# P times V in whole fp32 on the two column halves of the array, in place of two fp32r parts on the whole array

## The chip, the cores and the metric

The kernel runs on one core of a Trainium2 chip. The metric is the device time of one execution in microseconds (us). Of the kernel before, three runs were taken: 3003.30, 3003.54 and 3003.59 us, median 3003.54 us.

## The reference

One layer of an encoder is applied to two sequences of 1024 tokens, width 1024, in float32. What matters here is its attention. A projection gives queries, keys and values for two mixers of 8 heads each. Mixer A (head width 64) attends with three dilated windows, merged by their softmax denominators; mixer B has low-rank queries and keys of width 64 + 32 and dense softmax. Both have values of width 64:

```python
sc = jnp.einsum('bqhd,bkhd->bhqk', qblk, k, preferred_element_type=jnp.float32) * scale
p = jax.nn.softmax(sc, axis=-1)
return jnp.einsum('bhqk,bkhd->bqhd', p.astype(v.dtype), v, preferred_element_type=jnp.float32)
```

The outputs of both mixers are normalised, joined, projected and added to the input; then come a gated MLP with a width-3 convolution, and a last normalisation.

## The kernel before

**Number formats.** Most products have their fp32 operands split in two fp32r parts, hi and lo: ACT writes hi (a rounding copy), DVE writes lo = value - hi, and TensorE adds hi*hi, hi*lo and lo*hi (`product`, line 446). Transposes on TensorE and the small product `osum` are in plain fp32.

**Order.** Every engine has its program written out by hand, with semaphores between them. For each of the two sequences (a loop `s`) there are four phases, each closed by all engines: phase 0 makes the projections, phase 1 is attention, phase 2 the output projection and the norm, phase 3 the MLP.

**Phase 0, values.** Values come out as 128 tokens by 512 columns (8 heads of 64), in blocks. `values_hi` (line 902, ACT) writes the hi part of a block to a slot, `values_lo` (line 1218, DVE) waits for it and writes the lo part beside it, so that a head has 128 columns, hi and lo. `write_out` (line 862, ACT's DMA queue) writes the slot to DRAM (`d_va`, `d_vb`), and `load_values` (line 335, SP's queue) reads one head's values back to `v2_a` or `v2_b`, with two buffers each.

**Phase 1, attention.** Heads follow one another, 8 of mixer A, then 8 of mixer B. A head `n` has 8 query tiles `t` of 128. For each one:

- PE, `scores` (line 588): queries times keys, two halves of 512 keys. Mixer A takes 2 passes a half, mixer B takes 3.
- DVE, `row_min` (line 1268): the row minimum of the negated scores (in mixer A with the window mask added).
- ACT, `prob_tile` (line 943): exp, and its row sum.
- PE, `step` (line 622): eight 128x128 transposes of the probabilities (line 630), four to PSUM bank 4 and four to bank 5, and then the scores of tile t + 3.
- ACT and DVE, `step` (lines 952 and 1293): for each of the two banks ACT casts it to `pt_hi`, and then DVE writes `pt_lo` = bank - `pt_hi`.

Two query tiles make a group `g` with 256 moving columns. `pv` (line 596) adds, over 8 key tiles, `v2` (128 columns stationary, hi and lo values) times `pt_hi` (line 606) and times `pt_lo` (line 608), to bank 6. It comes in halves of 4 key tiles: one half follows each `step`, so PE's order is transposes, scores, (`osum`), half of P times V, transposes and so on (`body`, line 641, with the table `BODY`). At the end of a group ACT evicts bank 6 to `ot` (`evict`, line 948). `osum` (line 613) transposes `ot` back with the stationary operand `ot` and the moving `stk`, two identities one upon the other, so that it adds the upper and the lower 64 rows of `ot`: the products with the hi values and with the lo values. DVE multiplies by the reciprocal row sum and writes `o`.

Bank 4 and bank 5 come free when DVE has written `pt_lo` (`s_ptlo`); `LO_CREDIT` presets that semaphore, so that PE's first waits pass.

Of the kernel before, what the change touches and what calls it, by code (L numbers as in the profile page):

```python
# [13 lines left out]
P = 128  # L14
# [49 lines left out]

LO_CREDIT = 2
EV_CREDIT = 4
# [3 lines left out]
def encoder_kernel(nc: bass.Bass, x_seqs, g_attn, w_in, g_q, w_uq, g_kv, w_ukv, g_out, w_o, g_ffn,  # L70
                   w_up, conv_wb, w_down, g_final, ident, stack_ident, cos_at, sin_at, cos_bt, sin_bt,
                   cos_b, sin_b, minus_log_count, out):
    with ExitStack() as ctx:
# [66 lines left out]
        d_ka = scratch("d_ka", (2, 2, HEADS * 32, S))  # L140
        d_va = scratch("d_va", (HEADS * P, NT * P))
        d_qn = scratch("d_qn", (2, HEADS * HA, S))
        d_qr = scratch("d_qr", (2, 2, HEADS * 16, S))
        d_kn = scratch("d_kn", (2, HEADS * HA, S))
        d_kr = scratch("d_kr", (2, ROT, S))
        d_vb = scratch("d_vb", (HEADS * P, NT * P))

        o = place("o", [P, NT, D], F32, R_O)
        pt_hi = [place(f"pt_hi{i}", [P, NT, 2 * P], F32R, R_Q + 16 * i) for i in range(2)]
        pt_lo = [place(f"pt_lo{i}", [P, NT, 2 * P], F32R, R_Q + 16 * i + 8) for i in range(2)]  # L150
        logc = place("logc", [P, MASK_W], F32, R_Q + 56)
# [5 lines left out]
        k2 = [place(f"k2{i}", [P, 2, S], F32R, R_C + 4 + 12 * i) for i in range(2)]  # L157
        v2_a = [place(f"v2a{i}", [P, NT, P], F32R, R_C + 24 + 4 * i) for i in range(2)]

        qb = [place(f"qb{i}", [P, 2, S], F32R, R_Q + 32 + 16 * i) for i in range(2)]  # L160
        kb = [place(f"kb{i}", [P, 2, S], F32R, R_Q + 40 + 16 * i) for i in range(2)]
        v2_b = [place(f"v2b{i}", [P, NT, P], F32R, R_X + 4 * i) for i in range(2)]

# [50 lines left out]
        s_sc, s_max, s_pr = sem("scores_ready"), sem("row_min"), sem("probs_ready")  # L214
        s_pt, s_pthi, s_ptlo = sem("probs_transposed"), sem("pt_hi_split"), sem("pt_lo_split")
        s_pv, s_ot, s_rden = sem("pv_ready"), sem("ot_evicted"), sem("rden_ready")
# [34 lines left out]
        def v_parts(i):  # L251
            return block_slot(i)[:].rearrange("p a n -> p (a n)").rearrange("p (h x) -> p h x", x=P)


        @block.sync
        def _(sp):
# [26 lines left out]
            with sp.Fori(0, N_SEQ) as s:  # L283
# [51 lines left out]
                def load_values(v2, d_v, h, landed):  # L335
                    sp.dma_start(v2[h % 2][:].rearrange("p t c -> p (t c)").bitcast(F32),
                                 d_v[h * P:(h + 1) * P, :]).then_inc(landed[h % 2], 16)
# [107 lines left out]
        def _(pe):  # L445
# [22 lines left out]
            with pe.Fori(0, N_SEQ) as s:  # L468
# [127 lines left out]
                def pv(mixer, e, n, h, g, half):  # L596

                    if half != 1:
                        pe.wait_ge(s_ptlo, n * 16 + 4 * g + 4 + LO_CREDIT)
                        if g == 0:  # L600
                            pe.wait_ge(mixer[3][e], (s * (HEADS // 2) + h + 1) * 16)
                        pe.wait_ge(s_ot, n * 4 + (g + ONE))
                    keys = range(NT) if half is None else range(half * NT // 2, (half + 1) * NT // 2)
                    v2 = mixer[1]
                    for k in keys:
                        pe.matmul(bank(6)[:, 0:2 * P], v2[e][:, k, :], pt_hi[g % 2][:, k, :],  # L606
                                  start=(k == 0), stop=False)
                        mm = pe.matmul(bank(6)[:, 0:2 * P], v2[e][:, k, :], pt_lo[g % 2][:, k, :],  # L608
                                       start=False, stop=(k == NT - 1))
                    if half != 0:  # L610
                        mm.then_inc(s_pv, 1)
# [10 lines left out]
                def step(mixer, nxt, e, n, h_next, t):  # L622

                    pe.wait_ge(s_pr, n * 8 + t + 1)
                    for hb in range(2):

                        pe.wait_ge(s_ptlo, n * 16 + 2 * t + hb - 1 + LO_CREDIT)
                        for k in range(4):
                            c = (4 * hb + k) * P
                            tr = pe.transpose(bank(4 + hb)[:, k * P:(k + 1) * P], prob[t % 2][:, c:c + P], idn[:])  # L630
                        tr.then_inc(s_pt, 1)
                    if t + 3 < NT or nxt:
                        pe.wait_ge(s_pr, n * 8 + t + 2)
                    if t + 3 < NT:
                        scores(mixer, e, t + 3)
                    elif nxt:
                        if t + 3 == NT:
                            nxt[2](1 - e, h_next)
                        scores(nxt, 1 - e, t + 3 - NT)
# [144 lines left out]
        def _(act):  # L784
# [33 lines left out]
            with act.Fori(0, N_SEQ) as s:  # L818
# [43 lines left out]
                def write_out(i):  # L862

                    if i < B_BLOCKS:
                        hf, j = i // B_HALF, i % B_HALF
                        tok = slice(hf * HALF, (hf + 1) * HALF)
                        rows = ROT if j == 10 else P
                        if j < 2:
                            d = d_qr[:, j, :, tok]
                        elif j < 10:  # L870
                            d = (d_qn if j < 6 else d_kn)[:, (j - 2) % 4 * P:((j - 2) % 4 + 1) * P, tok]
                        elif j == 10:
                            d = d_kr[:, :, tok]
                        else:
                            rows, d = None, (d_vb, 4 * hf + j - 11)
                    elif i < V0:
                        j = i - B_BLOCKS
                        u, hf, r = j // 4, j // 2 % 2, j % 2
                        rows = P
                        d = (d_qa, d_ka)[u % 2][:, r, u // 2 * P:(u // 2 + 1) * P, hf * HALF:(hf + 1) * HALF]  # L880
                    else:
                        rows, d = None, (d_va, i - V0)
                    await_(act, s_blo, s * BLOCKS + i + 1)
                    if rows is None:
                        to = d[0].rearrange("(h p) (t c) -> p h t c", p=P, c=P)[:, :, d[1], :]
                        act.dma_start(to, v_parts(i).bitcast(F32)).then_inc(s_sl[i % SLOTS], 16)
                    else:
                        act.dma_start(d.rearrange("a p n -> p a n"),  # L888
                                      block_slot(i)[0:rows].bitcast(F32)).then_inc(s_sl[i % SLOTS], 16)
# [11 lines left out]

                def values_hi(i, src):

                    slot_free(i)
                    act.wait_ge(s_blk, s * BLOCKS + i + 1)
                    act.copy(v_parts(i)[:, :, 0:HA], src.rearrange("p (h x) -> p h x", x=HA)).then_inc(s_bhi, 1)

# [7 lines left out]
                for hf in range(2):  # L915
# [7 lines left out]
                    for t in range(4):  # L923
                        values_hi(i + 11 + t, bank((i + 11 + t + 4) % SLOTS))
                    if hf == 0:
# [10 lines left out]
                for t in range(NT):  # L936
                    values_hi(V0 + t, bank(t % 4))
                write_out(BLOCKS - 2)
# [13 lines left out]
                def step(n, t):  # L952
                    for hb in range(2):
                        act.wait_ge(s_pt, n * 16 + 2 * t + hb + 1)
                        act.copy(pt_hi[t // 2 % 2][:, 4 * hb:4 * hb + 4, t % 2 * P:(t % 2 + 1) * P],  # L955
                                 bank(4 + hb).rearrange("p (k n) -> p k n", k=4)).then_inc(s_pthi, 1)

# [160 lines left out]
        def _(dve):  # L1118
# [27 lines left out]
            dve.memset(eps[:], EPS).then_inc(s_eps, 1)  # L1146
            for s_free, n in ((s_ptlo, LO_CREDIT), (s_evd, EV_CREDIT), (s_ya, YA_CREDIT), (s_mid, ONE), (s_ot, ONE),
                              (s_hlo, ONE), (s_phase, ONE), (s_out, ONE), *((s_sl[i], ONE) for i in range(SLOTS))):
# [14 lines left out]
            with dve.Fori(0, N_SEQ) as s:  # L1163
# [53 lines left out]

                def values_lo(i, src):

                    dve.wait_ge(s_bhi, s * BLOCKS + i + 1)  # L1220
                    dve.tensor_tensor(v_parts(i)[:, :, HA:P], src.rearrange("p (h x) -> p h x", x=HA),
                                      v_parts(i)[:, :, 0:HA].bitcast(F32), ALU.subtract).then_inc(s_blo, 1)

# [16 lines left out]
                for hf in range(2):  # L1240
# [7 lines left out]
                    for t in range(4):  # L1248
                        values_lo(i + 11 + t, bank((i + 11 + t + 4) % SLOTS))
                    if hf == 0:  # L1250
# [13 lines left out]
                for t in range(NT):  # L1264
                    values_lo(V0 + t, bank(t % 4))
                end(dve)
# [26 lines left out]
                def step(n, t):  # L1293
                    for hb in range(2):
                        dve.wait_ge(s_pthi, n * 16 + 2 * t + hb + 1)
                        dst = (slice(None), slice(4 * hb, 4 * hb + 4), slice(t % 2 * P, (t % 2 + 1) * P))
                        dve.tensor_tensor(pt_lo[t // 2 % 2][dst], bank(4 + hb).rearrange("p (k n) -> p k n", k=4),  # L1297
                                          pt_hi[t // 2 % 2][dst].bitcast(F32), ALU.subtract).then_inc(s_ptlo, 1)

# [252 lines left out]
```

## Time and profile before

| what | value |
|---|---|
| median of 3 runs | 3003.54 us (3003.30 to 3003.59) |
| span of the profiled execution, first to last instruction | 2999.1 us |
| mean granted TensorE clock | 0.992 of full speed |
| busy: PE, DVE, ACT | 2916.8, 1767.3, 1236.1 us |
| DMA, mean rate | 85 GB/s |

The page gives the profiled execution's span, and no other time of it; the 4.4 us between that and the median lie before the first and after the last instruction. A record of PE lasts longer than the time to the next one's start, because matmuls are pipelined: what PE pays for one is read from start to start. PEld is the load of the stationary operand, which overlaps PE.

### The profile page before, as it was taken

The page shows a single profiled execution, that of the slowest core. Times are in us where ns is not written, and L with a number is a line of the kernel's source. Part 1 is how long each engine was busy: PE and PEld are TensorE (multiplying, and loading weights), DVE is VectorE, ACT ScalarE, POOL GpSimd, SP SyncE. Part 2 cuts the span into 40 slices and gives each one's busy share as a digit, 9 for nine tenths or more (in the row PEclk, how much of TensorE's full clock was granted, in tenths as well). Part 3 has the DMA queues.
Part 4 walks back from the last instruction along what each step waited for, and adds up shares of the span by engine and source line. Part 5 has one row for each costly group of instructions (what it writes and reads, how often), then busy time and mean ns, then how long its engine had stood idle before and what let it go on. Part 6 is the DMA issues. An engine that isn't in the chain of part 4 may idle for free.

```text
span 2999.1 us, 44433 instructions
## 1 busy us (share of the span) xinstructions
PE 2916.8 (97%) x16032; PEld 2529.7 (84%) x16032; DVE 1767.3 (59%) x2376; ACT 1236.1 (41%) x2021; POOL 0.2 (0%) x4
## 2 busy tenths in 40 slices
PE   7899999999999999999988999999999999999998
PEld 7688999989888888888776889999898888888887
DVE  6546887773545445444565478877735454444456
ACT  5316876672422222222353168766724212222223
POOL 0000000000000000000000000000000000000000
PEclk9999999999999999999999999999999999999999
DMA  4765324311211111112147663333112111111122
GB/s 153 265 193 155 88 61 115 72 44 36 57 50 59 46 42 49 49 43 70 64 154 252 189 155 84 85 90 73 43 36 64 52 53 42 42 49 49 49 63 77
DMA packets 221014, 255.89 MB, mean 85 GB/s; under 512 B 21984, under 2 KB 171360, under 8 KB 220896
## 3 DMA queue, kind: packets, MB, share of 16 engines
q1 hardware_dynamic: 167712, 199.28, 23.6%
q10 hardware_dynamic: 53184, 55.06, 5.4%
q8 instruction: 72, 1.18, 0.2%
q14 instruction: 46, 0.38, 0.0%
HBM read 190.86 MB, written 63.44 MB: 85 GB/s over the span
## 4 chain that ended last, share of the span: by engine, by line
PE 89%; DVE 3%; ACT 3%; issue 3%; DMA 1%; ACTq 1%; DVEq 0%; SPq 0%
PE pair L450 71%; PE pair L630 7%; PE pair L606 4%; PE pair L608 4%; PE pair L618 2%; DMA wst<-in_w_in 1%; PE pair L455 1%; ACTq L888 1%; DVE x L1442 0%; ACT junk L787 0%; ACT at_hi L796 0%; DVE at_lo L1133 0%; DVE wv_lo L1153 0%; ACT wv_hi L812 0%; ACT slot L900 0%
## 5 line engine op out<-in xcount | busy, mean ns | idle before, releaser
L450 PE MATMUL pair<-at_hi,wu_hi 128*128 128x512 f32 x1408 | 549.6, 390 | 5.8 <-DVE at_lo L1133 5.2
L450 PE MATMUL pair<-at_hi,wu_lo 128*128 128x512 f32 x1408 | 549.0, 390 | 0.0
L450 PE MATMUL pair<-at_lo,wu_hi 128*128 128x512 f32 x1408 | 548.9, 390 | 0.0
L1297 DVE TENSOR_TENSOR pt_lo<-pair,pt_hi 128x512 fp32r<-128x512 f32 x512 | 329.8, 686 | 157.0 <-ACT pt_hi L955 156.8
L955 ACT CAST pt_hi<-pair 128x512 fp32r<-128x512 f32 x512 | 275.7, 590 | 165.8 <-PE pair L630 157.9
L450 PEld LDWEIGHTS pair<-at_hi,wu_hi 128*128 128x128 f32 x1408 | 265.1, 188 | 62.2 <-DVE at_lo L1133 5.7
L1442 DVE TENSOR_TENSOR x<-pair,x 128x1024 f32<-128x1024 f32 x176 | 215.1, 1223 | 167.2 <-PE pair L450 167.2
L450 PEld LDWEIGHTS pair<-at_lo,wu_hi 128*128 128x128 f32 x1408 | 265.1, 188 | 55.0
L450 PEld LDWEIGHTS pair<-at_hi,wu_lo 128*128 128x128 f32 x1408 | 265.0, 188 | 55.0
L945 ACT ACTIVATE prob<-pair,mx 128x1024 f32<-128x1024 f32 x256 | 289.5, 1131 | 0.4 <-issue 0.4
L450 PE MATMUL pair<-wd_hi,h_hi 128*128 128x512 f32 x704 | 274.3, 390 | 1.2 <-DVE x L1442 1.2
L450 PE MATMUL pair<-wd_lo,h_hi 128*128 128x512 f32 x704 | 274.1, 389 | 0.0
L450 PE MATMUL pair<-wd_hi,h_lo 128*128 128x512 f32 x704 | 274.0, 389 | 0.0
L630 PE MATMUL pair<-idn,prob 128*128 128x128 f32 x2048 | 266.9, 273 | 0.9 <-DVE pt_lo L1297 0.9
L1405 DVE SCALAR_TENSOR_TENSOR cv<-pair,cw,cv 128x1023 f32<-128x1023 f32 x42 | 53.9, 1283 | 313.5 <-ACT cv L1047 313.5
L630 PEld LDWEIGHTS pair<-idn,prob 128*128 128x128 f32 x2048 | 229.3, 140 | 5.1 <-DVE pt_lo L1297 4.8
L450 PE MATMUL pair<-kb,qb 96*128 96x512 f32 x768 | 208.0, 406 | 0.8 <-ACT prob L945 0.8
L1013 ACT CAST wd_hi<-ust 128x1024 fp32r<-128x1024 f32 x44 | 44.3, 1053 | 341.6 <-PE pair L450 335.4
L1047 ACT ACTIVATE cv<-pair,cw 128x1024 f32<-128x1024 f32 x42 | 50.8, 1208 | 294.2 <-PE pair L450 294.2
L1276 DVE CUSTOM_DVE_ANT_0 pair<-pair,logc 128x1024 f32<-128x1024 f32 x128 | 156.5, 1224 | 4.7 <-PE pair L450 4.7
L450 PEld LDWEIGHTS pair<-wd_hi,h_hi 128*128 128x128 f32 x704 | 132.1, 188 | 31.8 <-DVE x L1442 2.1
L1279 DVE TENSOR_REDUCE mx<-pair 128x1 f32<-128x1024 f32 x128 | 156.0, 1219 | 0.0
(160 smaller groups left out, 5213.1 us busy)
## 6 DMA issues: line engine op xcount, KB each, us to landing
ust<-in_w_up SPq DMA_DIRECT2D x88, 512.0 KB, 3.8
ust<-in_w_down SPq DMA_DIRECT2D x44, 512.0 KB, 4.3
k<-d_ka SPq DMA_DIRECT2D x64, 256.0 KB, 5.4
wst<-in_w_in SPq DMA_DIRECT2D x15, 1024.0 KB, 5.4
xt<-in_x_seqs SPq DMA_DIRECT2D x18, 512.0 KB, 3.8
d_qn<-slot ACTq DMA_DIRECT2D x16, 512.0 KB, 5.3
d_kn<-slot ACTq DMA_DIRECT2D x16, 512.0 KB, 5.9
d_vb<-slot ACTq DMA_DIRECT2D x16, 512.0 KB, 6.1
```

The lines of the kernel that those rows point to most:

```text
L450: mm = pe.matmul(dst, lhs, rhs, start=(i == 0), stop=(i == n - 1))
L606: pe.matmul(bank(6)[:, 0:2 * P], v2[e][:, k, :], pt_hi[g % 2][:, k, :], start=(k == 0), stop=False)
L608: mm = pe.matmul(bank(6)[:, 0:2 * P], v2[e][:, k, :], pt_lo[g % 2][:, k, :], start=False, stop=(k == NT - 1))
L618: mm = pe.matmul(bank(7)[:, i * HA:(i + 1) * HA], ot[:, i * P:(i + 1) * P], stk[:], start=True, stop=True)
L630: tr = pe.transpose(bank(4 + hb)[:, k * P:(k + 1) * P], prob[t % 2][:, c:c + P], idn[:])
L945: act.activation(prob[t % 2][:], pair[t % 2][:], ACT.Exp, bias=mx[:, t % 4:t % 4 + 1], scale=-1.0, accum_out=den[:, e, t:t + 1]).then_inc( ...
L955: act.copy(pt_hi[t // 2 % 2][:, 4 * hb:4 * hb + 4, t % 2 * P:(t % 2 + 1) * P], bank(4 + hb).rearrange("p (k n) -> p k n", k=4)).then_inc(s ...
L1276: dve.tensor_tensor_reduce(sc, sc, logc[:, u0:u0 + S], 1.0, 3e38, ALU.add, ALU.min, m).then_inc(s_max, 1)
L1279: dve.tensor_reduce(m, sc, AXX, ALU.min).then_inc(s_max, 1)
L1297: dve.tensor_tensor(pt_lo[t // 2 % 2][dst], bank(4 + hb).rearrange("p (k n) -> p k n", k=4), pt_hi[t // 2 % 2][dst].bitcast(F32), ALU.subt ...
L1405: dve.scalar_tensor_tensor(buf[:, 1:S], u[:, 0:S - 1], cw[b][:, 0:1], buf[:, 1:S], ALU.mult, ALU.add).then_inc(s_c0, 1)
L1442: dve.tensor_tensor(x1[:, t, :], pair[2 + t % 2][:], x1[:, t, :], ALU.add).then_inc(s_ya, 1)
```

## The change

The transposed probabilities stay in plain fp32: ACT copies bank 4 to `pt`, DVE copies bank 5 to `pt`, each once, and neither waits for the other. At the end of its step ACT waits also for the second four transposes. The values are kept once, as fp32 with 64 columns a head: ACT copies the first 256 columns of a block to the slot, DVE the other 256, and the DRAM copies and `v2` are half as large. `pv` has one fp32 matmul for a key tile, with 64 stationary columns. Its output is rows 0 to 63 of bank 6 for even key tiles and rows 64 to 127 for odd ones, so each half of the array's columns sums four of the eight key tiles, and `osum` adds the two sums as before.

In the diff, the first `step` is ACT's and the second DVE's.

```diff
-                    for k in keys:
-                        pe.matmul(bank(6)[:, 0:2 * P], v2[e][:, k, :], pt_hi[g % 2][:, k, :],
-                                  start=(k == 0), stop=False)
-                        mm = pe.matmul(bank(6)[:, 0:2 * P], v2[e][:, k, :], pt_lo[g % 2][:, k, :],
-                                       start=False, stop=(k == NT - 1))
+                    for k in keys:
+                        mm = pe.matmul(bank(6)[k % 2 * HA:(k % 2 + 1) * HA, 0:2 * P], v2[e][:, k, :], pt[g % 2][:, k, :],
+                                       start=(k < 2), stop=(k >= NT - 2))
...
-                        pe.wait_ge(s_ptlo, n * 16 + 4 * g + 4 + LO_CREDIT)
+                        pe.wait_ge(s_pta, n * 8 + (2 * g + 2))
+                        pe.wait_ge(s_ptd, n * 8 + (2 * g + 2))
...
-                        pe.wait_ge(s_ptlo, n * 16 + 2 * t + hb - 1 + LO_CREDIT)
+                        pe.wait_ge(s_ptd if hb else s_pta, n * 8 + t)
...
                 def step(n, t):
-                    for hb in range(2):
-                        act.wait_ge(s_pt, n * 16 + 2 * t + hb + 1)
-                        act.copy(pt_hi[t // 2 % 2][:, 4 * hb:4 * hb + 4, t % 2 * P:(t % 2 + 1) * P],
-                                 bank(4 + hb).rearrange("p (k n) -> p k n", k=4)).then_inc(s_pthi, 1)
+                    act.wait_ge(s_pt, n * 16 + 2 * t + 1)
+                    act.copy(pt[t // 2 % 2][:, 0:4, t % 2 * P:(t % 2 + 1) * P],
+                             bank(4).rearrange("p (k n) -> p k n", k=4)).then_inc(s_pta, 1)
+                    act.wait_ge(s_pt, n * 16 + 2 * t + 2)
...
                 def step(n, t):
-                    for hb in range(2):
-                        dve.wait_ge(s_pthi, n * 16 + 2 * t + hb + 1)
-                        dst = (slice(None), slice(4 * hb, 4 * hb + 4), slice(t % 2 * P, (t % 2 + 1) * P))
-                        dve.tensor_tensor(pt_lo[t // 2 % 2][dst], bank(4 + hb).rearrange("p (k n) -> p k n", k=4),
-                                          pt_hi[t // 2 % 2][dst].bitcast(F32), ALU.subtract).then_inc(s_ptlo, 1)
+                    dve.wait_ge(s_pt, n * 16 + 2 * t + 2)
+                    dve.tensor_copy(pt[t // 2 % 2][:, 4:8, t % 2 * P:(t % 2 + 1) * P],
+                                    bank(5).rearrange("p (k n) -> p k n", k=4)).then_inc(s_ptd, 1)
...
-                def values_hi(i, src):
+                def values(i, src):
...
-                    act.copy(v_parts(i)[:, :, 0:HA], src.rearrange("p (h x) -> p h x", x=HA)).then_inc(s_bhi, 1)
+                    act.copy(block_slot(i)[:, 0, 0:COL].bitcast(F32), src[:, 0:COL]).then_inc(s_bhi, 1)
...
-                def values_lo(i, src):
+                def values_rest(i, src):
                     dve.wait_ge(s_bhi, s * BLOCKS + i + 1)
-                    dve.tensor_tensor(v_parts(i)[:, :, HA:P], src.rearrange("p (h x) -> p h x", x=HA),
-                                      v_parts(i)[:, :, 0:HA].bitcast(F32), ALU.subtract).then_inc(s_blo, 1)
+                    dve.tensor_copy(block_slot(i)[:, 0, COL:HALF].bitcast(F32), src[:, COL:HALF]).then_inc(s_blo, 1)
```

## Rows read from the trace of the kernel before

**Rows 1.** The page's head: span, and busy time with its share.

```profile
span 2999.1 us, 44433 instructions
PE 2916.8 (97%) x16032; PEld 2529.7 (84%) x16032; DVE 1767.3 (59%) x2376; ACT 1236.1 (41%) x2021; POOL 0.2 (0%) x4
```

**Rows 2.** The page's chain that ended last, by engine and by line.

```profile
PE 89%; DVE 3%; ACT 3%; issue 3%; DMA 1%; ACTq 1%; DVEq 0%; SPq 0%
PE pair L450 71%; PE pair L630 7%; PE pair L606 4%; PE pair L608 4%; PE pair L618 2%; DMA wst<-in_w_in 1%; PE pair L455 1%; ACTq L888 1%; DVE x L1442 0%; ACT junk L787 0%; ACT at_hi L796 0%; DVE at_lo L1133 0%; DVE wv_lo L1153 0%; ACT wv_hi L812 0%; ACT slot L900 0%
```

**Rows 3.** Busy time by stretch: length, engines (instructions), clock, DMA share, GB/s.

```profile
258.00:380.00 122.00, 122.00 (x904) 114.93 (x903) 105.61 (x208) 97.79 (x187) 0.00 (x0) 1.00 0.45 111
380.00:500.00 120.00, 120.00 (x860) 111.95 (x859) 95.53 (x167) 88.05 (x168) 0.00 (x0) 1.00 0.36 93
```

**Rows 4.** Groups by line and shape: busy us, mean ns, idle before.

```profile
L630 PE MATMUL pair<-idn,prob 128*128 128x128 f32 x2048 | 266.9, 273 | 0.9 <-DVE pt_lo L1297 0.9
L606 PE MATMUL pair<-pt_hi,v2b 128*128 128x256 f32 x512 | 133.3, 293 | 0.0
L618 PE MATMUL pair<-stk,ot 128*128 128x64 f32 x512 | 71.6, 262 | 5.2 <-ACT ot L950 5.2
```

**Rows 5.** Timeline of PE, attention, mixer A then B: start us, length us.

```profile
306.28 0.28 PE L606 MATMUL pair<-pt_hi,v2a 128*128 128x256 f32 x1
...
307.23 1.03 PE L630 MATMUL pair<-idn,prob 128*128 128x128 f32 x8
...
506.95 0.28 PE L606 MATMUL pair<-pt_hi,v2b 128*128 128x256 f32 x1
507.07 0.28 PE L608 MATMUL pair<-pt_lo,v2b 128*128 128x256 f32 x1
...
507.91 1.04 PE L630 MATMUL pair<-idn,prob 128*128 128x128 f32 x8
```

**Rows 6.** Timeline of PE, phase 0, fp32r products of 512 columns.

```profile
235.97 0.39 PE L450 MATMUL pair<-wv_hi,at_hi 128*128 128x512 f32 x1
...
242.78 0.39 PE L450 MATMUL pair<-wv_hi,at_hi 128*128 128x512 f32 x1
```

**Rows 7.** Timeline around the transposes of the rotary key, line 541.

```profile
103.82 0.39 PE L450 MATMUL pair<-ct_hi,ukv_lo 128*128 128x512 f32 x1
103.83 0.54 PEld L541 LDWEIGHTS pair<-idn,krot 128*32 128x32 f32 x4
104.05 0.60 PE L541 MATMUL pair<-idn,krot 128*32 128x128 f32 x4
...
104.41 0.47 PE L450 MATMUL pair<-ukv_hi,ct_hi 128*128 128x512 f32 x1
```

**Rows 8.** Line 618: one pair of products; then all, ns min/median/max.

```profile
503.30 0.56 PE L618 MATMUL pair<-stk,ot 128*128 128x64 f32 x4
...
L618 PE MATMUL pair<-stk,ot x512: 218/275/324, 261.5 to 2156.5; 128*128 128x64 f32 x171
```

**Rows 9.** Groups by line: eviction of the transposed probabilities by DVE and ACT.

```profile
L1297 DVE TENSOR_TENSOR pt_lo<-pair,pt_hi 128x512 fp32r<-128x512 f32 x512 | 329.8, 686 | 157.0 <-ACT pt_hi L955 156.8
L955 ACT CAST pt_hi<-pair 128x512 fp32r<-128x512 f32 x512 | 275.7, 590 | 165.8 <-PE pair L630 157.9
```

**Rows 10.** Timeline of ACT and DVE, first steps of attention.

```profile
252.15 1.22 DVE L1276 CUSTOM_DVE_ANT_0 pair<-pair,logc 128x1024 f32<-128x1024 f32 x1
252.38 1.19 ACT L955 CAST pt_hi<-pair 128x512 fp32r<-128x512 f32 x2
...
253.29 0.14 DVE L1276 DVE_READ_ACCUMULATOR2_ANT mx<- 128x1 f32 x1
...
254.72 1.19 ACT L955 CAST pt_hi<-pair 128x512 fp32r<-128x512 f32 x2
```

**Rows 11.** Groups by line: 256-column reads of PSUM by ACT and DVE.

```profile
L950 ACT COPY ot<-pair 128x256 f32<-128x256 f32 x128 | 47.7, 372 | 44.8 <-PE pair L608 37.7
L1355 DVE TENSOR_TENSOR x<-pair,x 128x256 f32<-128x256 f32 x64 | 26.9, 422 | 80.4 <-PE pair L450 80.4
```

More of the change, by code:

```diff
@@ L61 @@
 ENGINES = 4
-LO_CREDIT = 2
 EV_CREDIT = 4
@@ L140, in encoder_kernel @@
         d_ka = scratch("d_ka", (2, 2, HEADS * 32, S))
-        d_va = scratch("d_va", (HEADS * P, NT * P))
+        d_va = scratch("d_va", (HEADS * P, NT * HA))
         d_qn = scratch("d_qn", (2, HEADS * HA, S))
@@ L145, in encoder_kernel @@
         d_kr = scratch("d_kr", (2, ROT, S))
-        d_vb = scratch("d_vb", (HEADS * P, NT * P))
+        d_vb = scratch("d_vb", (HEADS * P, NT * HA))
         o = place("o", [P, NT, D], F32, R_O)
-        pt_hi = [place(f"pt_hi{i}", [P, NT, 2 * P], F32R, R_Q + 16 * i) for i in range(2)]
-        pt_lo = [place(f"pt_lo{i}", [P, NT, 2 * P], F32R, R_Q + 16 * i + 8) for i in range(2)]
+        pt = [place(f"pt{i}", [P, NT, 2 * P], F32, R_Q + 8 * i) for i in range(2)]
         logc = place("logc", [P, MASK_W], F32, R_Q + 56)
@@ L157, in encoder_kernel @@
         k2 = [place(f"k2{i}", [P, 2, S], F32R, R_C + 4 + 12 * i) for i in range(2)]
-        v2_a = [place(f"v2a{i}", [P, NT, P], F32R, R_C + 24 + 4 * i) for i in range(2)]
+        v2_a = [place(f"v2a{i}", [P, NT, HA], F32, R_C + 24 + 2 * i) for i in range(2)]
         qb = [place(f"qb{i}", [P, 2, S], F32R, R_Q + 32 + 16 * i) for i in range(2)]
         kb = [place(f"kb{i}", [P, 2, S], F32R, R_Q + 40 + 16 * i) for i in range(2)]
-        v2_b = [place(f"v2b{i}", [P, NT, P], F32R, R_X + 4 * i) for i in range(2)]
+        v2_b = [place(f"v2b{i}", [P, NT, HA], F32, R_X + 2 * i) for i in range(2)]
         x1 = place("x1", [P, NT, D], F32, R_C)
@@ L214, in encoder_kernel @@
         s_sc, s_max, s_pr = sem("scores_ready"), sem("row_min"), sem("probs_ready")
-        s_pt, s_pthi, s_ptlo = sem("probs_transposed"), sem("pt_hi_split"), sem("pt_lo_split")
+        s_pt, s_pta, s_ptd = sem("probs_transposed"), sem("pt_evicted_by_act"), sem("pt_evicted_by_dve")
         s_pv, s_ot, s_rden = sem("pv_ready"), sem("ot_evicted"), sem("rden_ready")
@@ L251, in v_parts @@
         def v_parts(i):
-            return block_slot(i)[:].rearrange("p a n -> p (a n)").rearrange("p (h x) -> p h x", x=P)
+            return block_slot(i)[:, 0, :].rearrange("p (h x) -> p h x", x=HA).bitcast(F32)
         @block.sync
@@ L335, in load_values @@
                 def load_values(v2, d_v, h, landed):
-                    sp.dma_start(v2[h % 2][:].rearrange("p t c -> p (t c)").bitcast(F32),
+                    sp.dma_start(v2[h % 2][:].rearrange("p t c -> p (t c)"),
                                  d_v[h * P:(h + 1) * P, :]).then_inc(landed[h % 2], 16)
@@ L884, in write_out @@
                     if rows is None:
-                        to = d[0].rearrange("(h p) (t c) -> p h t c", p=P, c=P)[:, :, d[1], :]
-                        act.dma_start(to, v_parts(i).bitcast(F32)).then_inc(s_sl[i % SLOTS], 16)
+                        to = d[0].rearrange("(h p) (t c) -> p h t c", p=P, c=HA)[:, :, d[1], :]
+                        act.dma_start(to, v_parts(i)).then_inc(s_sl[i % SLOTS], 16)
                     else:
@@ L923, in _ @@
                     for t in range(4):
-                        values_hi(i + 11 + t, bank((i + 11 + t + 4) % SLOTS))
+                        values(i + 11 + t, bank((i + 11 + t + 4) % SLOTS))
                     if hf == 0:
@@ L936, in _ @@
                 for t in range(NT):
-                    values_hi(V0 + t, bank(t % 4))
+                    values(V0 + t, bank(t % 4))
                 write_out(BLOCKS - 2)
@@ L1146, in _ @@
             dve.memset(eps[:], EPS).then_inc(s_eps, 1)
-            for s_free, n in ((s_ptlo, LO_CREDIT), (s_evd, EV_CREDIT), (s_ya, YA_CREDIT), (s_mid, ONE), (s_ot, ONE),
+            for s_free, n in ((s_evd, EV_CREDIT), (s_ya, YA_CREDIT), (s_mid, ONE), (s_ot, ONE),
                               (s_hlo, ONE), (s_phase, ONE), (s_out, ONE), *((s_sl[i], ONE) for i in range(SLOTS))):
@@ L1248, in _ @@
                     for t in range(4):
-                        values_lo(i + 11 + t, bank((i + 11 + t + 4) % SLOTS))
+                        values_rest(i + 11 + t, bank((i + 11 + t + 4) % SLOTS))
                     if hf == 0:
@@ L1264, in _ @@
                 for t in range(NT):
-                    values_lo(V0 + t, bank(t % 4))
+                    values_rest(V0 + t, bank(t % 4))
                 end(dve)
```

## The prediction

> **What bounds the kernel now.** I read the page's busy shares first: TensorE is busy for 97% of the span [rows 1]. The chain that ended last says the same: 89% of it is PE, with the P times V lines 606 and 608 at 4% each [rows 2]. The share of busy time is an average, so next I read the attention stage alone: in two stretches of 122 and 120 us PE is busy for all of both at a granted clock of 1.00, the higher of its two levels (2.4 GHz), while DVE and ACT have 13 to 27% free [rows 3]. So here time is the sum of what PE streams, and work taken off ACT or DVE returns nothing unless PE was waiting for it. The groups by line show how little it waits: the transposes (line 630) stood idle 0.9 us before 2048 instructions, lines 606 and 608 not at all [rows 4].
>
> The timeline then gives the pace of each kind of product, from start to start. A P times V half (four key tiles, two parts each, 8 matmuls of 256 columns) runs from 506.95 to the first transpose at 507.91 in mixer B, 0.96 us, and from 306.28 to 307.23 in mixer A, 0.95 us [rows 5]: 0.955 us, or 0.119 us each, against 0.107 us that 256 columns take at 2.4 GHz, one column a cycle. The 512-column fp32r products go from 235.97 to 242.78 in 30 steps, 0.227 us each [rows 6]; 512 cycles are 0.213 us.
>
> **What the change does to PE.** Lines 606 and 608 issue 16 fp32r matmuls for a group of two query tiles; the new loop issues 8 whole-fp32 ones with a 64-column stationary operand. How dear is whole fp32 here? Two rows bear on it. The transposes, fp32 with 128 moving columns, come 8 in 1.04 us, each of them lasting 0.273: (1.04 - 0.273)/7 = 0.110 us [rows 4, 5]. That could be the load of 128 stationary columns, but the four key transposes of line 541 load only 32 columns and keep the same pace, (0.60 - 0.273)/3 = 0.109 us [rows 7]. So fp32 streams two cycles a moving column. And an ordinary fp32 product is issued twice: line 618 makes 2 products x 4 groups x 16 heads x 2 sequences = 256, and has 512 records [rows 4]. I call one such pass T. With 256 moving columns it needs 512 cycles, as the products of rows 6 do, so T = 0.227 us (0.213 us if nothing but the columns counted). No row shows a long ordinary fp32 product, so the ends stay open: not below the 0.119 us of 256 columns at one cycle each, and not above four times what line 618 takes for 64 columns, 4 x (0.56 - 0.218)/3 = 0.456 us [rows 8]. I take 0.227, since both kinds of transpose show two cycles a column.
>
> A half has 4 key tiles, so 8 passes. How many windows of T that takes turns on whether the two halves of the columns work side by side. Nothing in the trace runs two matmuls at once, so the ends are 8T = 1.82 us (none overlaps) and 4T = 0.91 us (all do). What the rows do show is order: PE's records follow the program. The two passes of one product come one behind the other and go to the same half of the columns, so the order is A A B B A A B B. The second pass of A waits for the first, and B's first pass can only be issued behind it. So the windows are: A alone, A with B, B with A, A with B, B alone: 5T. The two lone windows can't be filled, because what stands on both sides of a half (scores or osum ahead, transposes behind) uses all 128 columns. I take 5T = 1.135 us: side by side, in order. That is 1.135 - 0.955 = 0.18 us more per half.
>
> Halves: lines 606 and 608 have four groups of 512 records, one of which stands here [rows 4], and 2048 in eights are 256. 256 x 0.18 = +46 us, all of it on the path, since PE has no idle time there to put it in.
>
> The Trainium skill's page "TensorE: Matmul & The Clock Gate" (Part 3, Packing small matmuls) says that matmuls in different column groups overlap with some 4 ns between starts, yet start and end in program order. By that rule the count is the same 5T; no run here shows it.
>
> **What it takes off ACT and DVE.** Per query tile one ACT cast of 0.59 us and one DVE subtraction of 0.69 us go, and the remaining pair no longer follow one another [rows 9]. In the steady part this is hidden already, by PE. The new ACT wait for the second four transposes costs nothing: they end 4 x 0.110 = 0.44 us behind the first four, and the copy ahead of that wait takes 0.59 us [rows 9]; queued behind it is the next exponential, which has its row minimum by then. PE's waits on two semaphores in place of one ask for evictions a whole step (2.7 us or more) old. Output eviction and osum keep their number and place. Loads of the values have half the bytes and are issued a head ahead, so nothing waits for them.
>
> PE does wait at the edges. In the first steps of a sequence's attention the casts start 2.34 us apart (252.38 and 254.72), with DVE never idle between; then DVE's row minimum, its read-out and one copy make 1.22 + 0.14 + 0.69 = 2.05 us [rows 9, 10], so 2 x 0.29 us for each of two sequences, about 1.2 us. A value block's eviction is a cast and a subtraction of the same 128x512 shape in series, 0.59 + 0.69 = 1.28 us [rows 9]; in two parts of 256 columns it is at most 0.372 + 0.422 = 0.79 us by the nearest rows [rows 11], so 0.49 us less. Once a sequence it is on the path to the first exponential: 1 us. Four times a sequence it may be on the path of the projection blocks, 4 us at most, and nothing where the write-out of the slots sets the pace; I take 2 us. The write-out has the same number of pieces, half as long; I cost that at nothing. Edges: -4 us, ends 0 and -6.
>
> **Sum.** +46 - 4 = +42 us on the profiled span of 2999.1 us: 3041 us. The median of the runs is 3003.54 us, 4.4 us more than that span for what lies around it, so the forecast is 3045.5 us.
>
> **Rivals.**
> 1. Both halves filled from first to last. If the two passes of neighbouring tiles interleave, a half is 4T = 0.91 us, 0.047 us less than now: -12 - 4 = -16 us, 2987.5 us; with T = 0.213 it is 2973. It decides as soon as a half takes fewer than 0.955/0.227 = 4.2 windows. For it: it is the count that two half arrays allow. Against it: the two passes of a product are issued by one call in the code, and the ends of a half have full-width neighbours.
> 2. No overlap, so the change does not do what it says: 8T = 1.816 us, +0.861 us x 256 = +220, less 4: 3219.5 us. For it: no row shows two matmuls side by side. Against it: the halves share neither stationary columns nor output partitions.
> 3. Side by side, but with the array emptied at each change between full and half width. A P times V record lasts 0.28 us and the next starts 0.12 us behind it [rows 5], so 0.16 us of tail is covered now and would lie bare; two changes a half: 2 x 0.16 x 256 = +82 on the forecast, 3127.5 us. Against it: going into and out of the 32-column products of line 541, starts are 0.23 us apart (103.82, 104.05), and ends too (104.05 + 0.60 and 104.41 + 0.47) [rows 7], as in rows 6. It stays open whether those ran as a column tile. The Trainium skill's page "TensorEngine Tiling (Array Packing)", Key Properties, states that a change of tiling mode drains the engine; the rows of line 541 show no such drain.
> 4. T is another than the transposes suggest. With 0.119 us, 5T is 0.6 us, and time falls by some 91 us; with 0.456 us it rises by over 300.
>
> **How the numbers follow.** Forecast 0.37, rival 1 0.22, rival 2 0.17, rival 3 0.15, rival 4 0.04 (half of it faster), and 0.05 for a draw, about 4.2 windows. A measurement of this kernel can tell about 0.2% from no change. Faster: 0.22 + 0.02 = 0.24. Same: 0.05. Slower: 0.37 + 0.17 + 0.15 + 0.02 = 0.71. The range from 2980 to 3130 us holds the forecast, the draw, rival 3 and nearly all of rival 1; what it leaves out is rival 2, a little of rival 1 and rival 4. The forecast's own range, T from 0.213 to 0.227 and the edges from 0 to -6, is 3026 to 3050 us.
>
> **What would show it.** In the profile after, a P times V half from its first record to the first transpose: 1.13 us by the forecast, 0.91, 1.82 or about 1.45 by rivals 1, 2 and 3. Starts of a B pass close behind the start of A's second pass show the halves side by side; starts all 0.227 us apart would show them one after another. PE should still be busy for all of both stretches, ACT and DVE freer. The forecast is wrong if the half is not near 1.13 us, or if PE waits in the steady part for an eviction.

## The result and the profile after

The changed kernel takes 3041.48 us, the median of 4 runs (3040.89 to 3045.29), against 3003.57 us before (4 runs, 3003.3 to 3004.17): a ratio of 1.013, with a 95% interval from 1.0116 to 1.0144. It is slower by 38 us where the forecast said 42. The profiled run took 3041.15 us, 1.8 us more than its span. The executions of the kernel before that list both show the same 1.8 us (3003.41 and 3001.6, for one); of the 4.4 us that the prediction put around the span of 2999.1 us, the rest is a difference between executions. Forecast and median move alike with it, so the rise of 42 us is untouched.

The head of the page after:

```profile
span 3039.4 us, 43403 instructions
PE 2959.8 (97%) x16032; PEld 2397.4 (79%) x16032; DVE 1628.2 (54%) x2120; ACT 1113.3 (37%) x1765; POOL 0.2 (0%) x4
```

Its chain that ended last, by line:

```profile
PE pair L448 70%; PE pair L627 9%; PE pair L605 8%; PE pair L615 2%; DMA wst<-in_w_in 1%; PE pair L453 1%; ACTq L885 1%; ACT junk L784 1%; DVE x L1436 0%; DVE at_lo L1130 0%; ACT at_hi L793 0%; DVEq L238 0%; DVE wv_lo L1150 0%; DVE slot L1212 0%; ACT slot L897 0%
```

DVE lost 139 us of work and ACT 123 us [rows 1], and next to none of it came back: the chain is still PE, with the transposes at 9% (7% in [rows 2]) and P times V as dear as lines 606 and 608 together. The stretches of [rows 3] say why. Columns as there: length, then busy us (and instructions) of PE, PEld (weight loads), DVE, ACT and POOL, clock, DMA share, GB/s:

```profile
258.00:380.00 122.00, 122.00 (x851) 88.67 (x851) 79.56 (x156) 74.57 (x136) 0.00 (x0) 1.00 0.37 90
```

PE is busy throughout, as before, and does fewer matmuls in the same time (851 for 904). What is new stands in the column that the prediction did not read, PEld. The groups of the transposes and of P times V (busy, mean ns, then idle time before them and its releaser):

```profile
L627 PE MATMUL pair<-idn,prob 128*128 128x128 f32 x2048 | 280.0, 280 | 0.0
L627 PEld LDWEIGHTS pair<-idn,prob 128*128 128x128 f32 x2048 | 220.0, 141 | 97.2 <-issue 96.2
L605 PE MATMUL pair<-pt,v2b 128*64 128x256 f32 x1024 | 138.3, 392 | 0.0
L605 PEld LDWEIGHTS pair<-pt,v2b 128*64 128x64 f32 x1024 | 62.2, 136 | 45.2 <-issue 22.0
L1291 DVE COPY pt<-pair 128x512 f32<-128x512 f32 x256 | 176.9, 691 | 194.5 <-PE pair L627 194.5
L951 ACT COPY pt<-pair 128x512 f32<-128x512 f32 x256 | 150.1, 586 | 253.7 <-PE pair L627 253.7
```

The transposes' loads of the kernel before:

```profile
L630 PEld LDWEIGHTS pair<-idn,prob 128*128 128x128 f32 x2048 | 229.3, 140 | 5.1 <-DVE pt_lo L1297 4.8
```

Weight loads now stand idle 97.2 us ahead of the transposes, 96.2 of it waiting for nothing that the profile shows; before it was 5.1 us. PE's own rows hide this: a record that ends late still counts as busy.

One P times V half of the changed kernel in the timeline, seen through narrow windows (a row is a run of one kind of instruction that meets the window; xN counts them):

```profile
505.66 0.40 PE L448 MATMUL pair<-kb,qb 96*128 96x512 f32 x1
505.99 0.14 PEld L605 LDWEIGHTS pair<-pt,v2b 128*64 128x64 f32 x2 [0.37 <-issue]
505.99 0.44 PE L605 MATMUL pair<-pt,v2b 128*64 128x256 f32 x2
...
506.26 0.60 PE L605 MATMUL pair<-pt,v2b 128*64 128x256 f32 x4
506.69 0.39 PE L605 MATMUL pair<-pt,v2b 128*64 128x256 f32 x2
507.00 0.14 PEld L627 LDWEIGHTS pair<-idn,prob 128*128 128x128 f32 x1 [0.39 <-issue]
507.00 0.33 PE L627 MATMUL pair<-idn,prob 128*128 128x128 f32 x1
```

The eight passes start two at a time: 505.99, 506.26, 506.47 and 506.69 (the two of a pair 6 ns apart in the records). That is four windows, not five, and nobody stands alone. From the second on they are 0.216 us apart. What fills the rest is at both ends. The last scores product starts at 505.66, and such products follow each other by 0.23 us, so the first pass is 0.10 us late; it lasts 0.43 us instead of 0.379, and the second pair comes 0.05 us late. At the other end the first transpose starts 0.10 us after 506.69 + 0.216, lasts 0.33 us instead of 0.273, and the second follows it by 0.17 instead of 0.11 us. Both times the weight load starts together with its matmul and not ahead of it.

From start of transposes to start of transposes, the steps of a pair of query tiles in mixer B:

```profile
499.74 1.10 PE L627 MATMUL pair<-idn,prob 128*128 128x128 f32 x8
...
503.57 1.09 PE L627 MATMUL pair<-idn,prob 128*128 128x128 f32 x8
...
507.00 1.10 PE L627 MATMUL pair<-idn,prob 128*128 128x128 f32 x8
```

A pair takes 7.27 us, against 6.87 before (501.04 to 507.91); in mixer A 6.32 against 5.94. So a half costs 0.20 us more in B and 0.19 in A: with the 0.955 us of before 1.155 and 1.145 us, of which 4 x 0.216 = 0.864 are passes and 0.28 to 0.29 the two changes between full and half width. That is theory 2 of the experiments, made from this trace; theory 1 is the forecast's count.

### The profile page after: what moved, and what is told of

Its sections match the earlier page's. It is cut to its first block, busy times and chain, and to the rows that moved or that the text cites. A ratio compares the mean times of both kernels' runs of the same rounds, so it can differ in the third digit from the quotient of the medians.

```text
span 3039.4 us, 43403 instructions
## 1 busy us (share of the span) xinstructions
PE 2959.8 (97%) x16032; PEld 2397.4 (79%) x16032; DVE 1628.2 (54%) x2120; ACT 1113.3 (37%) x1765; POOL 0.2 (0%) x4
## 4 chain that ended last, share of the span: by engine, by line
PE 89%; DVE 3%; issue 3%; ACT 2%; DMA 1%; ACTq 1%; DVEq 0%; SPq 0%
PE pair L448 70%; PE pair L627 9%; PE pair L605 8%; PE pair L615 2%; DMA wst<-in_w_in 1%; PE pair L453 1%; ACTq L885 1%; ACT junk L784 1%; DVE x L1436 0%; DVE at_lo L1130 0%; ACT at_hi L793 0%; DVEq L238 0%; DVE wv_lo L1150 0%; DVE slot L1212 0%; ACT slot L897 0%
## 5 line engine op out<-in xcount | busy, mean ns | idle before, releaser
L627 PEld LDWEIGHTS pair<-idn,prob 128*128 128x128 f32 x2048 | 220.0, 141 | 97.2 <-issue 96.2
L1291 DVE COPY pt<-pair 128x512 f32<-128x512 f32 x256 | 176.9, 691 | 194.5 <-PE pair L627 194.5
L627 PE MATMUL pair<-idn,prob 128*128 128x128 f32 x2048 | 280.0, 280 | 0.0
L951 ACT COPY pt<-pair 128x512 f32<-128x512 f32 x256 | 150.1, 586 | 253.7 <-PE pair L627 253.7
```

Source lines behind the costliest of these rows:

```text
L951: act.copy(pt[t // 2 % 2][:, 0:4, t % 2 * P:(t % 2 + 1) * P], bank(4).rearrange("p (k n) -> p k n", k=4)).then_inc(s_pta, 1)
L1291: dve.tensor_copy(pt[t // 2 % 2][:, 4:8, t % 2 * P:(t % 2 + 1) * P], bank(5).rearrange("p (k n) -> p k n", k=4)).then_inc(s_ptd, 1)
```

## Experiments

Each is measured beside the kernel before on the same chip; differences to the changed kernel are against its 3041, and beside the runs the kernel before took 3001.8 to 3003.6 us.

**1. Another order.** The products of one half of the columns are issued one behind the other.

```
-                    for k in keys:
+                    for k in sorted(keys, key=lambda k: (k // 4, k % 2)):
```

> Only the order of the four P times V products of a visit differs: both products of columns 0 to 63, then both of columns 64 to 127. Theory 1 (the forecast's: passes start in order, one overlaps the next only where that is of the other half; 0.227 us a pass, changes of width cost nothing): four passes of one half, then four of the other, side by side at one place only, 7 passes long, 1.59 us instead of 1.135: +0.45 us x 256 visits = +116, about 3158 us. Theory 2 (the two halves run beside each other all the way, 4 stretches of 0.216 us, and the two changes of width cost 0.27 us together): if each half works off its passes by itself, whatever the order they come in, nothing changes, 3041 us; if theory 2's overlap needs neighbouring products of different halves, 7 stretches, 1.78 us instead of 1.137: +0.65 x 256 = +166, about 3207 us.

Measured: 3039.09 us (ratio to before 1.0122, 1.0105 to 1.0139), the changed kernel's time. The first window of a visit holds two records, as before:

```profile
505.79 0.44 PE L605 MATMUL pair<-pt,v2b 128*64 128x256 f32 x2
```

They start 14 ns apart, and passes of one half at least 0.21 us apart (experiment 2), so they belong to different halves. So order does not decide. Theory 1 falls, and overlap does not need neighbouring products of different halves.

**2. One half only.**

```
-  bank(6)[k % 2 * HA:(k % 2 + 1) * HA, 0:2 * P] ... start=(k < 2), stop=(k >= NT - 2)
+  bank(6)[0:HA, 0:2 * P] ... start=(k == 0), stop=(k == NT - 1)
   (eviction and sum of halves read 64 rows)
```

> All eight key tiles use columns 0 to 63, so nothing can run side by side; the sum of the two halves then adds 64 rows only. Theory 1: 8 passes of 0.227 us, 1.82 us a visit instead of 1.135: +0.68 x 256 = +175, about 3217 us. Theory 2: 8 passes of 0.216 us and the same two changes of width, 2.00 us instead of 1.137: +0.86 x 256 = +221, about 3262 us, and the trace shows the 0.10 us ahead of the first pass and ahead of the first transpose as before. The difference between this kernel and the changed one is what working side by side saves.

Measured: 3282.02 us (1.0931, 1.0913 to 1.0949), +241. A step with the sum of halves, and from 504.08 one without:

```profile
499.22 1.09 PE L627 MATMUL pair<-idn,prob 128*128 128x128 f32 x8
...
504.08 1.09 PE L627 MATMUL pair<-idn,prob 128*128 128x128 f32 x8
...
506.51 1.94 PE L605 MATMUL pair<-pt,v2a 128*64 128x256 f32 x8
508.38 0.33 PE L627 MATMUL pair<-idn,prob 128*128 128x128 f32 x1
```

The one without takes 4.30 us against 3.43 (503.57 to 507.00 above), +0.87 where theory 2 says 0.86. The one with it takes 4.86 against 3.83, 0.16 us more than that, and 128 such steps make 20 us, about the rest of the 241: the sum of halves now has 64 rows, a change of height that the expectation had not counted. Working side by side saves 0.87 us a half; the forecast gave it 0.68.

**3 and 4. One visit for a pair of tiles, on both kernels.**

```
-                            pv(mixer, e, n, h, t // 2 - 1, t % 2)
+                            if t % 2 == 0:
+                                pv(mixer, e, n, h, t // 2 - 1, None)
   (likewise for the last group and the next head's first)
```

> The two visits of a pair of query tiles become one: eight products at the first of the two places, none at the second, so 128 visits and 256 changes of width instead of 256 and 512. Theory 1: 9 passes of 0.227 us long instead of twice 5: -0.227 x 128 = -29, about 3012 us. Theory 2: 8 stretches of 0.216 us and one pair of changes instead of two: -0.27 x 128 = -35, about 3007 us. The times are too near to decide; the trace does: eight or nine stretches, and the gap ahead of the first pass and the first transpose once per pair of tiles. A third reading (the price lies in each pass, not in the change): no gain, 3041 us.

> The same edit on the kernel before, whose products use the full width throughout: 16 matmuls in one visit instead of twice 8. Both theories: nothing to save, 3003 us within 3. If it is faster by some 30, the gain of the same edit on the changed kernel comes from the place of the work and not from the changes of width.

Measured: on the changed kernel 3010.86 us (1.0029, 1.0017 to 1.004), 30 us less; on the kernel before 3035.59 us (1.0114, 1.0097 to 1.0131), 34 us more. One pair of tiles of the first:

```profile
500.20 1.09 PE L627 MATMUL pair<-idn,prob 128*128 128x128 f32 x8
501.05 1.64 PE L448 MATMUL pair<-kb,qb 96*128 96x512 f32 x6
502.52 1.04 PE L627 MATMUL pair<-idn,prob 128*128 128x128 f32 x8
...
505.26 1.95 PE L605 MATMUL pair<-pt,v2b 128*64 128x256 f32 x16
507.14 0.33 PE L627 MATMUL pair<-idn,prob 128*128 128x128 f32 x1
```

A pair takes 6.94 us, 0.33 less than 7.27: one pair of changes (0.29 in mixer A). The transposes that follow scores (502.52) last 1.04 us again as in [rows 5], those that follow half-width work 1.09. The visit's starts, 0.216 us apart, make eight windows. Over 64 pairs of each mixer this is 40 us, and 30 came: most of the rest was lost at the ends of the two sequences, whose last 15 steps take 55.1 and 55.8 us against 53.6 in the changed kernel, where fewer visits should have saved some 2; PE waits there for ACT's exponential and evictions.

The control missed its 3003 us, and its trace shows why. On the kernel before, steps are alternately short and long, and in mixer A the short ones run into the evictions in two parts (timeline, the idle time before a row in brackets):

```profile
304.55 0.42 PEld L630 LDWEIGHTS pair<-idn,prob 128*128 128x128 f32 x4 [0.47 <-DVE pt_lo L1296]
```

Its group of these loads over the whole span (busy, mean ns, idle before and releaser):

```profile
L630 PEld LDWEIGHTS pair<-idn,prob 128*128 128x128 f32 x2048 | 229.7, 141 | 52.3 <-DVE pt_lo L1296 43.0 <-issue 0.2
```

Loads wait 43 us for the second part, which the changed kernel no longer has, and a pair of mixer A takes 6.38 us against 5.94. In mixer B, where nothing waits, the control's pair takes 6.89 us against 6.87: the place of the work is worth nothing there, so the 0.33 us belong to the changes of width.

**5. Whole fp32 at full width.**

```
-  bank(6)[k % 2 * HA:(k % 2 + 1) * HA, 0:2 * P], v2[e][:, k, :], ...
+  bank(6)[:, 0:2 * P], v2[e][:, min(k, 6):min(k, 6) + 2, :].rearrange("p k x -> p (k x)"), ...
```

> P times V in whole fp32 stays, but each product takes two neighbouring key tiles of V as 128 stationary columns, so that the array never changes width (what is computed is not the reference's sum: each half also gets a neighbour's product). Nothing runs side by side: 8 passes of 256 columns a visit. Theory 2, the price belongs to the change of width: 8 x 0.216 = 1.73 us instead of 1.15, +0.58 x 256 = +148, about 3190 us, and the first pass and the first transpose start without the gap. Rival, the price belongs to entering and leaving whole fp32 of this shape: 1.73 + 0.30 = 2.03 us, +0.88 x 256 = +225, about 3266 us, gaps as in the changed kernel. Theory 1 (0.227 us a pass, no price): 1.82 us, about 3215 us.

Measured: 3190.12 us (1.0621, 1.0605 to 1.0637), theory 2's figure. The loads ahead of the transposes (line 628 here) no longer wait for issue, and the transposes are back at 273 ns:

```profile
L628 PE MATMUL pair<-idn,prob 128*128 128x128 f32 x2048 | 266.4, 273 | 0.0
L628 PEld LDWEIGHTS pair<-idn,prob 128*128 128x128 f32 x2048 | 240.3, 141 | 26.4 <-issue 0.2
L605 PE MATMUL pair<-pt,v2b 128*128 128x256 f32 x1024 | 245.2, 382 | 0.0
```

By the steps a half takes 1.74 us, where 8 x 0.216 is 1.73. So whole fp32 alone costs its passes and nothing at the ends.

**6. Half width without fp32.**

```
-  pt: F32 ... v2[e][:, k, :], pt[g % 2][:, k, :],
+  pt: BF16 ... v2[e][:, k, :].bitcast(BF16)[:, 1::2], pt[g % 2][:, k, :],
```

> The two halves of the columns stay, but the probabilities are evicted as bf16 and V is read as the upper halves of its fp32 words, so a product is one pass of a quarter of the cycles (the result has bf16's precision). A visit is two pairs of products side by side: 2 x 0.12 = 0.24 us of passes. Theory 2, the price belongs to the change of width whatever the type: 0.24 + 0.30 = 0.54 us instead of 1.15, -0.61 x 256 = -156, about 2885 us, and the gaps ahead of the first product and the first transpose are there. Rival, the price belongs to whole fp32: 0.24 us, -0.91 x 256 = -233, about 2808 us, no gaps.

Measured: 2876.89 us (0.9585, 0.9571 to 0.96), near theory 2 and 69 us from its rival. A visit, its ends as in the changed kernel:

```profile
522.96 0.14 PEld L605 LDWEIGHTS pair<-pt,v2b 128*64 128x64 bf16 x4
522.96 0.41 PE L605 MATMUL pair<-pt,v2b 128*64 128x256 bf16 x4
523.30 0.14 PEld L627 LDWEIGHTS pair<-idn,prob 128*128 128x128 f32 x1 [0.20 <-issue]
523.30 0.33 PE L627 MATMUL pair<-idn,prob 128*128 128x128 f32 x1
```

The first transpose lasts 0.33 us and its load comes with it, although no pass of P times V is fp32. By the steps a half takes 0.48 us, which leaves some 0.24 for the two changes if its two passes take the 0.12 us each of the expectation. So the price belongs to the change of width, and with experiment 2 it does not need the second half of the columns.

**7. Three key tiles to one half, one to the other.**

```
+  bank(6)[k % 4 // 3 * HA:(k % 4 // 3 + 1) * HA, 0:2 * P] ... start=(k in (0, 3))
```

> Three of a visit's four key tiles go to columns 0 to 63 and one, issued last, to columns 64 to 127; the sum of the halves is the same. Six passes of one half in a row, then two of the other. If each half works off its passes by itself (what the run with the other order suggests), the short half's two passes stand at the start of the visit, beside the long half's first two, and a visit is six stretches: 6 x 0.216 + 0.29 = 1.59 us instead of 1.15, +0.44 x 256 = +112, about 3153 us. If passes start in the order of the program, the short half's first stands beside the long half's last at best: seven stretches, 1.80 us, +0.65 x 256 = +167, about 3208 us. A second question for the trace: the increment that releases the eviction hangs on the short half's product, which was issued last. If it fires when that product ends, ScalarE's copy of the result (now 0.05 us behind the visit's last pass, having waited for it) begins up to 0.86 us before the long half is done; if it fires in the order of issue, the copy keeps its place behind the last pass.

Measured: 3147.67 us (1.0483, 1.0466 to 1.0501): six stretches. But the short half does not begin at once:

```profile
522.49 0.43 PE L605 MATMUL pair<-pt,v2b 128*64 128x256 f32 x1
...
522.75 0.65 PE L605 MATMUL pair<-pt,v2b 128*64 128x256 f32 x3
...
523.24 0.75 PE L605 MATMUL pair<-pt,v2b 128*64 128x256 f32 x3
...
524.05 0.37 ACT L947 COPY ot<-pair 128x256 f32<-128x256 f32 x1 [1.57 <-PE pair L605]
```

At first there is one record alone; the short half's first starts 6 ns after the long half's third (522.97), when three passes of that half still wait. With the order of experiment 1 three are waiting as the visit begins, and there the other half starts at once. So in these runs PE looks past three passes that cannot start yet. The short half's first pass lasts 0.43 us, its second follows 0.27 us later, and its load came together with it, though the width does not change there: so 0.05 of the 0.15 us lost at the start of a visit is paid by the first pass of a half, wherever it stands. The increment kept its place: the copy begins 0.05 us behind the visit's last pass, as in the changed kernel, though the short half's second pass, begun at 523.24, was done by its record 0.37 us before that one.

**8. Groups of four query tiles.** P times V moves 512 columns, in one visit for four tiles; eviction, sum of halves and scaling likewise; semaphore counts halve.

```
-        pt = [place(f"pt{i}", [P, NT, 2 * P], F32, R_Q + 8 * i) for i in range(2)]
+        pt = [place(f"pt{i}", [P, NT, 4 * P], F32, R_Q + 16 * i) for i in range(2)]
...
+        PV_AT, EVICT_AT = {(0, 4): 0, (1, 0): 1}, {(0, 5): 0, (1, 1): 1}
...
+                    for k in range(NT):
+                        mm = pe.matmul(bank(6)[k % 2 * HA:(k % 2 + 1) * HA, 0:4 * P], v2[e][:, k, :], pt[g][:, k, :],
+                                       start=(k < 2), stop=(k >= NT - 2))
```

> The changed kernel with P times V and its sum of halves in groups of four query tiles: eight products of 512 columns in one visit where there were four visits of four products of 256. Probabilities once evicted take half the room of the two parts, so two buffers of four tiles fit. 64 visits instead of 256. Theory 2 (0.30 us a visit for its two changes of width, passes of 0.43 us): 8 x 0.43 + 0.30 = 3.74 us for four tiles instead of 4 x 1.15 = 4.60: -0.86 x 64 = -55, about 2986 us, under both kernels. Theory 1 (passes in order, 9 of 0.454): 4.09 instead of 4.54: -29, about 3012 us. What can eat the gain: three steps of about 1.9 us in a row in the first kind of head, where VectorE has a minimum and an eviction of about 1.9 us together in each.

Measured: 2996.07 us, median of 11 runs (ratio to before 0.998, 0.9971 to 0.9989): 45 us under the changed kernel, 7 under the kernel before. Four tiles:

```profile
521.23 1.09 PE L625 MATMUL pair<-idn,prob 128*128 128x128 f32 x8
...
531.31 3.65 PE L604 MATMUL pair<-pt,v2b 128*64 128x512 f32 x16
534.89 1.09 PE L625 MATMUL pair<-idn,prob 128*128 128x128 f32 x8
```

13.66 us, against 2 x 7.267 = 14.53: -0.87 in mixer B (-0.85 in A), as expected of three pairs of changes saved. Over 32 fours of each mixer this is 55 us, and 45 came. The saving is whole in the middle of a sequence; the 10 us that are missing stand at its ends: from the last transpose to the last sum of halves 8.5 and 8.8 us pass instead of 5.2, since four tiles' P times V now lies behind it. Besides, in the last heads PE waits, for ACT above all. Its two longest waits in the stretch from 604 to 660 us (us in total, times, longest):

```profile
PE pair L625 <- ACT pt L942: 1.8, 2, 1.5
PE pair L449 <- ACT prob L933: 0.9, 1, 0.9
```

How much of the 10 us these waits make was not taken apart.

## Why the prediction was right, and where it was not

The sum came out: +46 us for the steady part and -4 for the edges were forecast; from a sequence's first P times V pass to its last transpose the trace shows +22.68 us, twice, so +45.4, and -5.0 for all else in the two profiled executions (-7.5 by the medians). The edges were right in kind too: first transpose to first pass fell from 6.61 to 5.86 us. At 0.19 to 0.20 us for each of its 125 halves that stretch would have grown by 24.5 us; most of the other 1.8 us came back at an edge that the prediction did not list, the last steps of a sequence, where PE before still waited for ACT (one step takes 4.35 us, its like 3.65). A half was to take 1.135 us and takes 1.145 to 1.155. Yet the count behind that number was wrong, in two steps that nearly cancel, and that they do is luck.

**"A half has 4 key tiles, so 8 passes ... 5T."** This step failed. It read the order of PE's records as a rule for the two halves and concluded that A's second pass keeps B's first from being issued. Experiments 1 and 7 show that each half works off its own passes, whatever their order, up to three waiting ones. Four windows, as in rival 1; its doubt, that a half has full-width neighbours at its ends, cost a price and no window. The Trainium skill's page "TensorE: Matmul & The Clock Gate", Part 3, states that matmuls start and end strictly in program order; here that holds inside a half, and between the halves experiment 7 has a product that was issued last start three passes before the last of those issued ahead of it.

**T.** It was put at 0.227 us from [rows 6]; whole fp32 with 256 moving columns goes at 0.216, at half width and at full (experiment 5). 4T is then 0.864 us: by passes alone the change would have gained (0.955 - 0.864) x 256 = 23 us. The upper bound for T was misread as well: the last of line 618's four records lasts 0.275 us, not the shortest's 0.218, and 4 x (0.56 - 0.275)/3 is 0.38 us, not 0.456; only rival 4 rested on it.

**The change of width, costed at nothing in the forecast.** Rival 3 named it and priced it at 0.32 us a half; it is 0.28 to 0.29 by the steps, 0.33 and 0.29 by experiment 3, and over 256 halves, at 0.28 to 0.29, it is 72 to 74 us. So the truth is rival 1's count with rival 3's price, a pair that the prediction never put together. What talked the price away was line 541: starts 0.23 us apart, so no gap. The row between said more [rows 7]: a load of line 541 begins at 103.83, beside the product that began at 103.82, so it was pulled ahead as loads are where the width stays, and unlike the loads at both ends of a visit. Those transposes paid for no change; what width the array then had, no row shows. The Trainium skill's page "TensorEngine Tiling (Array Packing)", Key Properties, states that a change of mode drains the engine and that tiles work independently. The second agrees with experiments 1 and 7; with the first agrees that each change took 0.12 to 0.17 us, though no row shows the emptying itself.

**What was left out as hidden.** Right: PE waits for no eviction in the steady part, and the 262 us taken off ACT and DVE return only at the edges. Indirectly they matter more: the control shows that evictions in two parts cost the one-visit order 34 us, and whole probabilities for four tiles take just the room that the two parts for two tiles had.

**The marks named beforehand.** "1.13" was to show the forecast, and 1.145 to 1.155 did come; but the mark for side by side, a B pass close behind A's second pass, did not: B starts beside A's first. A length that fits does not prove the count; the starts inside it do.

## What to carry to other kernels

Before using column halves, price the visit and not the matmul: each change between full and half width costs the start of the next load and matmul, so few long visits (512 columns, four tiles) came out 7 us under the kernel before, and many short ones 38 us over it. Look for it in PEld's idle time "issue", since PE itself stays at 100% busy. When a forecast's number comes out, check its terms in the trace all the same: here a missed gain of 0.27 us and a missed price of 0.28 to 0.29 us a half happened to add up to a good prediction.

## What the runs showed of the hardware that was not expected

- Products in different halves of the columns overlap even when all of one half are issued first; in these runs up to three waiting passes were looked past.
- Whole fp32 with 256 moving columns: two records a product, 0.216 us each, at 64 and at 128 stationary columns; with 512 columns 0.43 us.
- A change of width costs 0.12 to 0.17 us each way: the two of a visit 0.28 to 0.33 us with whole fp32, some 0.24 with bf16.
- The first pass of a half lasts 0.43 us and holds up the next by 0.05, also in the middle of a visit (experiment 7).
- An increment on the product issued last did not fire before the longer half was done by its record (experiment 7).
